# Transposes by DMA, the convolution on VectorE and the attention's gate product on GpSimd

### Which function is being tuned?

```python
shift, scale, gate = split(silu(c) @ w_ada + b_ada, 3)
h = rms_norm(x, norm_g) * (1 + scale) + shift
xl, gl, q, k, v, ga = split(h @ w_in)                # six parts of 512 columns
xl = causal_depthwise_conv(xl, conv_w, conv_b)       # width 4, each channel by itself
r = sigmoid(xl @ blockdiag(w_a) + b_a); i = sigmoid(xl @ blockdiag(w_i) + b_i)
a = exp(-8 * r * softplus(-lam))
y_lru = scan(h_t = a_t * h_{t-1} + sqrt(1 - a_t**2) * i_t * xl_t) * silu(gl)
# 8 heads of 64: q, k normalised per head; each query sees its own block of 256
# keys (causal) and the 3 past blocks with the highest q . mean(k)
y_att = moba_attention(rms_norm(q), rms_norm(k), v) * silu(ga)
out = x + gate * (concat(y_lru, y_att) @ w_out)
```

### What does the change do?

The transposes of HN and Y become transposing transfers issued by SP (`dma_start_transpose`), straight from SBUF to SBUF. HT and YA get two buffers, HN has two slots in place of four. VectorE scales and shifts HT in place. ScalarE reads the projection `zx` twice, once into XL as before, once scaled by the last tap into XC; VectorE adds the other three taps in three passes over XC. VectorE's division writes a tile of its own, FO (two buffers), and GpSimd multiplies FO by the gate GA into Y. The matrices DW and their load go. The weights of the output gate are loaded into free parts of KV in place of WO, so w_out can be loaded without waiting for them. All order strings are new, and SP has one of its own.

```diff
@@ TensorE
-            elif k == "tr":
...
-                        o = e.transpose(w16(st)[:, kk * 256 + u * 128:kk * 256 + u * 128 + 128],
-                                        HN[:, pair * 2 + u, (half * 4 + kk) * 128:(half * 4 + kk + 1) * 128], IDENT)
...
             elif k in ("zq", "zk", "zx", "zl"):
-                w.wait_ge(d_w, wn("tr", n, 3))
+                w.wait_ge(d_ht, (n, 1))
...
-            elif k == "cv":
...
-                for jj in range(4):
-                    o = e.matmul(wb(st)[:, :], DW[:, i * 4 + jj, :], XL[:, i % 2, jj:jj + 512], start=(jj == 0), stop=(jj == 3))
...
-            elif k == "yt":
...
-                        o = e.transpose(w16(st)[:, hp * 256 + qt * 128:hp * 256 + (qt + 1) * 128], Y[:, hp, qt, :], IDENT)
             elif k == "ou":
-                w.wait_ge(a_w, wn("yt", 0, B))
                 for c in range(4):
+                    w.wait_ge(ld_y[c], B)
@@ ScalarE
             elif k == "zx":
-                w.wait_ge(p_w, wn("cv", *xl_before(n, i)))
-                w.wait_ge(d_lru, ("tail",) + xl_before(n, i))
-                e.activation(XL[:, i % 2, 3:515], wb(st)[:, :], AF.Copy).then_inc(a_w.sem, a_w.tick(m))
+                w.wait_ge(d_lru, ("t0",) + xl_before(n, i))
+                e.activation(XL[:, i % 2, 3:515], wb(st)[:, :], AF.Copy).then_inc(a_lru.sem, a_lru.tick(("xl", n, i)))
             elif k == "cv":
-                e.activation(LS[i % 2]["XC"], wb(st)[:, :], AF.Identity, bias=PAR[:, P_CONVB + i:P_CONVB + i + 1]) \
+                e.activation(LS[i % 2]["XC"], W[m % 3][:, :], AF.Identity, bias=PAR[:, P_CONVB + i:P_CONVB + i + 1],
+                             scale=PAR[:, P_CONVW + i * 4 + 3:P_CONVW + i * 4 + 4]) \
-            elif k == "yt":
-                e.activation(YA[:].rearrange("p h n -> p (h n)"), w16(st)[:, :], AF.Copy).then_inc(a_w.sem, a_w.tick(m))
@@ VectorE
-            elif k == "tr":
...
-                    o = e.tensor_scalar(HT[:, kt, pair * 256:(pair + 1) * 256], w16(st)[:, kk * 256:(kk + 1) * 256],
-                                        AMOD[:, kt, s:s + 1], ADAF[:, kt, s:s + 1], ALU.mult, ALU.add)
+            elif k == "mo":
+                for u in (i * 2, i * 2 + 1):
+                    w.wait_ge(ld_h[u], (n, u))
+                for kt in range(8):
+                    h = HT[:, n % 2, kt, i * 256:(i + 1) * 256]
+                    o = e.tensor_scalar(h, h, AMOD[:, kt, n // 4:n // 4 + 1], ADAF[:, kt, n // 4:n // 4 + 1], ALU.mult, ALU.add)
+                o.then_inc(d_ht.sem, d_ht.tick((n, i)))
+            elif k in ("c2", "c1", "cv"):
+                t = {"c2": 2, "c1": 1, "cv": 0}[k]
...
+                e.scalar_tensor_tensor(XC, XL[:, i % 2, t:t + 512], PAR[:, P_CONVW + i * 4 + t:P_CONVW + i * 4 + t + 1], XC,
+                                       ALU.mult, ALU.add).then_inc(d_lru.sem, d_lru.tick(("t%d" % t, n, i)))
             elif k == "fin":
-                e.tensor_tensor(OT[:, 0:256].rearrange("p (a d) -> p a d", d=64), ov[:, :, 0:64], bcast(rd, [[1, 4], [0, 64]]),
+                w.wait_ge(g_y, H - 2)
+                e.tensor_tensor(FO[:, H % 2, :].rearrange("p (a d) -> p a d", d=64), ov[:, :, 0:64], bcast(rd, [[1, 4], [0, 64]]),
                                 ALU.mult).then_inc(d_ob.sem, d_ob.tick(H))
-                e.tensor_tensor(Y[:, hp, :, :], OT[:, 0:256].rearrange("p (q d) -> p q d", q=2),
-                                GA[:, (B % 2) * 2:(B % 2) * 2 + 2, hp * 128:(hp + 1) * 128], ALU.mult) \
@@ GpSimd
+            elif k == "fy":
+                w.wait_ge(d_ob, H)
+                w.wait_ge(d_w, wn("zg", B // 2, (B % 2) * 2 + 1))
+                w.wait_ge(ld_y[hp], B - 1)
+                e.tensor_tensor(Y[:, hp, :, :], FO[:, H % 2, :].rearrange("p (q d) -> p q d", q=2),
+                                GA[:, (B % 2) * 2:(B % 2) * 2 + 2, hp * 128:(hp + 1) * 128], ALU.mult) \
@@ SP
+            elif k == "ht":
+                w.wait_ge(d_hn, (n, i))
+                for z in ("zq", "zk", "zx", "zl"):
+                    w.wait_ge(p_w, wn(z, n - 2, 3))
...
+                e.dma_start_transpose(out=HT[:, n % 2, :, i * 128:(i + 1) * 128], in_=HN[:, i % 2, :]) \
+                    .then_inc(ld_h[i].sem, ld_h[i].tick((n, i)))
+            elif k == "yd":
+                w.wait_ge(g_y, i)
+                w.wait_ge(p_w, wn("ou", B - 2, 3))
+                e.dma_start_transpose(out=YA[:, B % 2, hp, :].rearrange("p (a q) -> p a q", a=2),
+                                      in_=Y[:, hp, :, :].rearrange("p a q -> p (a q)")).then_inc(ld_y[hp].sem, ld_y[hp].tick(B))
```

More of the change, by code:

```diff
@@ L85 @@
[L85 to L89, removed]
@@ new lines @@
+    "nonmmnionmmjnoffenmfnmmndnnmmdnnmbmmgnbbngmmhnkjmnicncmmenobnmmglnhgmnbnmminogjnnmmononhmmhbbnmmgnenmmncnmmhnbnm"
+    "mgnegnnhmmhjinmmnhcnmmknonmmnfnmmnonloimmjndnnmmdmnfnnmmononmmffnnmmonnmmonmmnenmmknnmmnnjimmndnmmnennlmmonmmnmn"
+    "dmmninnmmnbnnjmmfngmfnnmmhdmmnfnfmnbnnmmemmgnnbnbmmnijmnnmgengmhmnnmmnoijmmhbnnogbemnomngonmnmihnmmnjbncnhchegdb"
+    "mmgchchmjdniodnbogmbnbogmmnchoehbngcgbnmmhciehmmnnjgfbmminnhjbgdnnmmgooohcfhnfnmmodnfbnmmenmmgenmonhdmmnnjdcmnio"
+    "minnjbbngogmmohcbbgnmnhmenmgbhnmmnbmmggnnihbhemgbcgnjmnhdnhmmihnmjkcnnmfnonoldmmfnmmnonnmmfdnmmfndnnmmoneknmmbnm"
@@ new lines @@
+    "mncijnnmmgbmmnennommlnbgnmmnchnnmmoijnmmgnbnhmmognohbbngnmmcnnmmghenmmbnegnhnmmbimmnnghjdhnmminfhnjnmmkcnnmmonon"
+    "ldmmeonmmnnmmnmndnmmnonmmknnimmjnmnfmmnnenlmmnnmnmmnonmmnmnnmnmmnijnmommnnonmmnnmnmnmmnondnmmfmnnmnmmnnmmnfnmmnm"
+    "nnmmnnmmnmnonmmnonmmnnmnmmnmnnonooooo")
+ACT_ORDER = (
+    "aaaaaaccbbbbaabbbccmadmegegadddhijfhjfibkffmegcmcmhiembgbmmbjhijbkmbmegacmcfiegmhdbfmmhbjfijmfakmdmbmmmecgdamegd"
+    "mhmjbimmbhijbkbmcmbmbmcabegmcmmbimhfmdmmjegmdmlmmammhjikmfammffmmegmmddmbmmbbmmihmcjacegmmbmlmmbmhmjmimkmmbbmmae"
+    "mmgmmcbmmegmmimmhmcmammfmjmlhmmjimmdmdfmmkmmffmmammmmegmmmmimmhdmmjmemgmmmladmmhmmjbmimmffmmkdmmmffbmmegmmbabmmh"
+    "immemgmmmjhijbkmmbegmmammhmmbiccaegdbmmjccaidhjmdbkmbbmmcaegbcbmmhcegimmfbhmimbjdajkmcfmmfamdfbmmegmegmmadmidmcm"
+    "hjhmbibjkmmcbbmmaegmbmmbmhjbmegbcimmdmhmijmmcfklammdmmfmmadfmmdfmmegmmbmmchmmibmmegmmlbmmjcmmhimmbjmkmbbmmcmmegm"
+    "bmegmmbhmmidmmhfimmjmmcjlkmdmmmmmmegdmmmmhmmmjimmfmmmmmelgmmmmmmmhjmmimmmmmmkdmmmmmmmmffmmmmmmmmmmmmmmmm")
@@ new lines @@
+POOL_ORDER = (
+    "aaaaffaabcbcbcbaacbcbecbcdadabcdgdggdgbcdbcbcbcebgcgddabgcgbdcadbgcdggdbcabcbcbgdbcbccbcdabcdggdgagaddbcggdbcagd"
+    "bcbcbcgdbgacdbcbcdgdaggdadggdgdgabcddgbcabbccdbbcadcggabcgbcdddagdbcgbcggdbcbcdgbdcadggbbcacdagdbcggdgdagbcbcdbc"
+    "gbcdbcbacbcgbcddgagdgadgdbcgdgbcbcdbcdbcbgcbcgdbcdgdgdgddggdggddggdg")
+SP_ORDER = (
+    "bbbbaabaabbbeafaebcbacccabccccdeadbedcaecdecbcbaaddeecccbbcaadcccdcceeabbdecccdbaeadbabccdcecabeafbdedacccbceadc"
+    "dbeeccccafcbadcecbdaebacddebccecaccbabdebccdedcdccceeccccddceedecccdcdeecccdedd")
@@ L125, in rows @@
     qk = [("qk", H, g) for H in range(64) for g in range(G0[H], G0[H + 1])]
-    yt = [("yt", 0, B) for B in range(16)]
     ou = [("ou", B, x) for B in range(16) for x in range(4)]
-    pe = [ada, row("tr"), zqk, row("zv"), row("zg"), row("zx"), row("zl"), ss, bc, row("cv"), row("gr"), row("gi"), sel,
-          mt, qk, [("pv", H, g) for k, H, g in qk], yt, ou, gate]
+    pe = [ada, zqk, row("zv"), row("zg"), row("zx"), row("zl"), ss, bc, row("gr"), row("gi"), sel,
+          mt, qk, [("pv", H, g) for k, H, g in qk], ou, gate]
     act = [row("xl"), zqk, row("zv"), row("zg"), row("zx"), row("zl"), row("cv"), row("gr"), row("gi"), row("gx"),
-           [("sq", n, p) for n in range(NT) for p in range(2)], mt, yt, qk]
-    dve = [ada, row("xl"), row("xn"), row("tr"), zqk, ss, bc, [("km", n, i) for n, i in q_ if i >= 4], row("zx"), row("zl"),
-           row("zg"), row("cv"), row("gi"), row("s1"), row("s2"), row("s3"), sel,
+           [("sq", n, p) for n in range(NT) for p in range(2)], mt, qk]
+    dve = [ada, row("xl"), row("xn"), [("mo", n, p) for n in range(NT) for p in range(2)], zqk, ss, bc, [("km", n, i) for n, i in q_ if i >= 4], row("zx"), row("zl"),
+           row("zg"), row("c2"), row("c1"), row("cv"), row("gi"), row("s1"), row("s2"), row("s3"), sel,
            [("fin", 0, H) for H in range(64)], ou, gate]
-    pool = [row("xl"), ss, row("rx", q_), [("tri", H, G0[H + 1] - 1) for H in range(64)], [("ones", 0, 0), ("wo", 0, 0)]]
-    return pe, act, dve, pool
+    pool = [row("xl"), ss, row("rx", q_), [("tri", H, G0[H + 1] - 1) for H in range(64)], [("ones", 0, 0), ("ones", 0, 1)], [("wg", 0, 0), ("wo", 0, 0)],
+            [("fy", 0, H) for H in range(64)]]
+    sp = [row("xd", us[4:]), row("ht"), [("yd", 0, H) for H in range(64)], [("st", B, a) for B in range(16) for a in range(2)],
+          [("rl", B, a) for B in range(16) for a in range(2)], [("gl", 0, x) for x in range(3)]]
+    return pe, act, dve, pool, sp
 def orders():
     out = []
-    for order, row in zip((PE_ORDER, ACT_ORDER, DVE_ORDER, POOL_ORDER), rows()):
```

(164 more changed lines are left out.)

102 lines of the change are left out of this document (40 added, 62 removed).

### Where does the old version spend its time?

The page is one execution under the profiler, slowest core; times in us unless marked ns, Lnnn a source line. Parts: engine busy times, 40 slices in busy tenths (PEclk is TensorE's granted clock), DMA queues, the critical chain, the costliest instruction groups (busy, mean ns, idle before and its releaser), DMA issues.

```text
span 829.6 us, 20607 instructions; the slowest of 8 cores (825.7 to 829.6 us)
## 1 busy us (share of the span) xinstructions
PE 758.0 (91%) x7056; PEld 404.2 (49%) x7056; DVE 545.1 (66%) x1204; ACT 595.5 (72%) x781; POOL 275.8 (33%) x261
## 2 busy tenths in 40 slices
PE   0277899999999999999999999999999999999895
PEld 0233344545555555555555554545555555555452
DVE  0226587688877867667466788777778767546343
ACT  2113658766878787889899756778778797989970
POOL 9008124523650245211123445503651145111000
PEclk9999999999999999999999999999999999999997
DMA  8999914541203112231101313231203011120212
GB/s 176 174 200 176 132 52 86 119 153 53 78 27 128 27 50 80 75 106 53 53 26 45 110 31 114 87 128 53 77 27 103 27 53 53 30 74 27 78 41 113
DMA packets 24486, 68.33 MB, mean 82 GB/s; under 512 B 2241, under 2 KB 8513, under 8 KB 24386
## 3 DMA queue, kind: packets, MB, share of 16 engines
q1 hardware_dynamic: 14402, 51.55, 18.4%
q0 software_dynamic: 9984, 15.47, 12.8%
HBM read 65.70 MB, written 16.78 MB: 99 GB/s over the span
## 4 chain that ended last, share of the span: by engine, by line
PE 81%; DMA 6%; ACT 4%; DVE 3%; issue 3%; POOL 2%; another core or an unknown queue 0%; DVEq 0%; ACTq 0%; SPq 0%; POOLq 0%
PE W L367 24%; PE W L507 13%; PE W L392 11%; PE OB L487 9%; PE S L460 8%; DMA WI<-w_in 5%; PE S L466 4%; PE W L411 3%; ACT PT L595 2%; PE W L403 2%; PE W L359 2%; PE W L416 2%; PE W L422 1%; PE W L398 1%; PE W L496 1%
## 5 line engine op out<-in xcount | busy, mean ns | idle before, releaser
L367 PE MATMUL W<-HT,WI 128*128 128x512 bf16 x1024 | 240.6, 381 | 8.3 <-DMA WI<-w_in 6.3
L595 ACT ACTIVATE PT<-S 128x1024 bf16<-128x1024 f32 x224 | 222.5, 1023 | 29.1 <-PE S L466 19.1
L868 POOL TENSOR_TENSOR PT<-PT,CB 128x512 bf16<-128x512 bf16 x64 | 80.7, 1262 | 305.3 <-ACT PT L591 305.3
L856 POOL TENSOR_TENSOR RSC<-SM 128x8 bf16<-128x8 f32 x64 | 114.6, 1792 | 117.1 <-DVE SM L661 116.9
L367 PEld LDWEIGHTS W<-HT,WI 128*128 128x128 bf16 x1024 | 94.7, 98 | 114.3 <-issue 16.2
L487 PEld LDWEIGHTS OB<-KV,PT 128*128 128x128 bf16 x2176 | 90.4, 97 | 54.4 <-issue 31.4
L487 PE MATMUL OB<-KV,PT 128*128 128x65 bf16 x2176 | 108.5, 193 | 6.3 <-ACT PT L595 2.7
L392 PE MATMUL W<-WI,HT 128*128 128x512 bf16 x480 | 113.0, 379 | 0.2 <-ACT KV L536 0.2
L460 PE MATMUL S<-QR,KV 64*128 64x256 bf16 (+1 forms) x1152 | 101.0, 266 | 3.3 <-ACT PT L595 3.3
L656 DVE COPY TMP<-W 128x512 f32<-128x512 f32 x64 | 44.0, 689 | 43.1 <-ACT SQ L530 37.3
L507 PE MATMUL W<-WO,YL 128*128 128x512 bf16 x256 | 67.4, 387 | 1.5 <-ACT YA L582 1.3
(11 more groups left out here) (113 smaller groups left out, 1059.9 us busy)
## 6 DMA issues: line engine op xcount, KB each, us to landing
X<-x SPq DMA_DIRECT2D x63, 512.0 KB, 3.9
out<-X SPq DMA_DIRECT2D x32, 512.0 KB, 2.7
WI<-w_in POOLq DMA_DIRECT2D x5, 1024.0 KB, 58.0
KV<-w_ada POOLq DMA_DIRECT2D x8, 512.0 KB, 24.4
WO<-w_ada POOLq DMA_DIRECT2D x8, 256.0 KB, 78.7
WO<-w_out POOLq DMA_DIRECT2D x1, 2048.0 KB, 17.7
WI<-w_in POOLq DMA_DIRECT2D x8, 128.0 KB, 34.3
PT<-x SPq DMA_DIRECT2D x1, 512.0 KB, 23.3
```

The costliest lines, as they stand in the source:

```text
L367: o = e.matmul(wb(st)[:, :], WI[:, kt, ft * 128:(ft + 1) * 128], HT[:, kt, :], start=(kt == 0), stop=(kt == 7))
L595: e.activation(PT[:, g % 2, :], S[g % 2][:, :], AF.Exp).then_inc(a_ex.sem, a_ex.tick(g))
L856: e.tensor_tensor(RSC[:, c:c + 8], sm(S_SSQS + c, S_SSQS + c + 8), bcast(sm(S_NHALF), [[0, 8]]), ALU.pow).then_inc(g_rsc.sem, g_rsc.tick(( ...
L868: e.tensor_tensor(p, p, bcast(TRI, [[0, 2], [0, 2], [1, 128]]), ALU.mult).then_inc(g_tri.sem, g_tri.tick(H))
```

### What were the times without the change?

| | before |
|---|---|
| time, median of 3 runs | 831.27 us (831.18 to 832.2) |
| the profiled execution: time, span of its slowest core | 831.22 us, 829.6 us |
| TensorE matmul busy | 758.0 us (91%) |
| VectorE busy | 545.1 us (66%) |
| ScalarE busy | 595.5 us (72%) |
| GpSimd busy | 275.8 us (33%) |
| chain that ended last, by engine | PE 81%, DMA 6%, ACT 4%, DVE 3%, issue 3%, POOL 2% |
| load of 512 KB of x, from issue to landing | 3.9 us (median of 63) |
| mean granted TensorE clock of the core | 0.992 |

### What happened to the run time?

Slower: a run takes 4.9% more time than it did.

The changed kernel takes 872.12 us (median of 4 runs, 871.26 to 872.6) against 831.22 us: 1.049 times as long (95% interval 1.0472 to 1.0509), 40.9 us more. The comparisons leave out runs in which some cores were granted a lower clock than the others; of the fifth experiment's four runs two are left.

The account below looks back on a forecast made before the run. The prediction took TensorE to bound the kernel from 120 to 780 us. From 831 us it took off 63 us of TensorE work and added 20 us of new waits, giving 788 us, range 758 to 850 us.

Parts of the forecast that it names:

- Nearly all of it lies behind the start, where TensorE waits for weights anyway.: Start of the kernel: nearly all of the 63.4 us taken off TensorE was said to lie after it.
- The strongest way to the other side: DMA queue: slow transposing transfers fill its 90 us per 512 tokens, kernel ends near 900 us; slower overall had chance 0.26.
- So work taken from TensorE should come off the end.: From 120 to 780 us: TensorE, 98% busy, is the bound, so its relief shortens the kernel until another engine fills.
- The sum of 63.4 us: TensorE's relief: convolution matmuls 32.9 us, transposes of normalised input 20.7 and of gated attention output 9.8.
- VectorE at most 587 us: VectorE over the whole kernel: busy time rises from 545 to at most 587 us, 75% of a 780 us span.
- About 20 us of new waits: Charge of about 20 us added for engines in fixed order and a longer chain over VectorE passes and a transfer.
- all run at 75 to 85% in the middle: Middle of the changed kernel: VectorE, ScalarE and GpSimd each 75 to 85% busy, none passing TensorE's remaining 695 us.

Follow-up runs that it names:

- the fifth experiment: Changed kernel with TensorE transposing the first two tiles' HN, w_out loaded late and the first tile's order put back: 831.7 and 831.9 us against 831.01 before.

### Why was the prediction wrong?

The main cause of the 40.9 us is the start. There the transposing transfers run beside the weight loads and take 12.1 to 34.8 us each against 4.5 us later on, and ScalarE and VectorE, which work through fixed lists, stand behind them. The changed kernel is 54.4 us late when GpSimd masks its 16th block of exponentials (300.6 us against 246.3) and wins 13.6 us from there to the last. With the first two of eight tiles transposed by TensorE again, and all but one step of VectorE's list as changed, it took 837.9 us in place of 872.1; with the load of w_out and the order of the first tile put back too, 831.8 us, level with the kernel before. Against the forecast of 788 us, which had nothing for the start and 43 us won behind it, 54 of the missing 84 us lie in the start (counted to the 16th block) and 30 behind it.

Step by step:

- **"Nearly all of it lies behind the start, where TensorE waits for weights anyway."** This failed, and it cost most. As far as it goes it is right of the work taken away, but the step put what the change adds to the start at nothing, without a reason. It measured 54.4 us. Before, TensorE transposed the first tiles between the loads, at 22.5 and 42 us, and had 71.6 us of work done by 120 us; after, 21.5. The new transfer needs the DMA, which was already the full resource there (DMA share 0.97 and 1.12 in the first two stretches of 40 us before).
- **The strongest way to the other side: the queue of the transposes sets the pace, if the large ones take over 12 us and the small ones over 5.** The right suspect in the wrong place. From 200 us on they took 4.5 and 3.1 us (median), and the engines' waits for them come to 2.8 us on VectorE and 2.9 us on TensorE. Only in the start were the large ones over 12 us, and the kernel ended between the forecast and the 900 us of this way.
- **"So work taken from TensorE should come off the end."** This failed too. In the kernel before, with three of four convolution matmuls left out and nothing put elsewhere, TensorE worked 18.1 us less and the kernel ended 4.5 us sooner (826.54 us). A busy share of 98% did not mean that what is taken from TensorE comes off the end: a quarter of it did, and TensorE waited for the rest.
- **The sum of 63.4 us, 32.9 for the convolution, 20.7 and 9.8 for the transposes.** Mis-sized: busy time fell by 38.0 us, from 758.0 to 720.0. Busy times of one engine's groups must not be added, contrary to what was said of the table of before: the 22 groups of TensorE's matmuls before add up to 928.7 us, while the engine was busy 758.0, so groups overlap. By that ratio 63.4 would be an estimated 52 us; the rest of the difference was not worked out.
- **VectorE at most 587 us.** Nearly right: 591.6 us, with 835 ns for a pass over XC in place of 734. It cost little: with two of the three passes cut to one column, VectorE worked 40.1 us less and the kernel ended 4.7 us sooner (833.2 against 837.9 us).
- **About 20 us of new waits, for a fixed order and longer chains.** Near in size, but in part by luck: from 200 to 780 us TensorE was idle 10.1 us before (580 less 569.9) and 26.1 us after (580 less 553.9), 16 us more. With three of four convolution matmuls left out and nothing put elsewhere, so without a longer chain, it was already idle 20.5 us there, 10.4 more.
- **That "all run at 75 to 85% in the middle".** Misread for GpSimd, which worked 40 and 46 us of the two stretches of 100 us shown of before, and 49 and 55 after. ScalarE's free share there is 18 to 26%, and not 20 to 25.

What is not settled: with the start put back the first mask still comes 15 us later than in the kernel before. The trace points to the order of TensorE's list, which has the second tile's transposes ahead of that mask, and to a lower granted clock (0.74 against 0.93), but no run moved them. Nor was it isolated which chain takes up the relief of TensorE in the middle; two of VectorE's three convolution passes are worth 4.7 us, and GpSimd's gate product was not tested by itself.

### What carries over to other kernels?

Before moving work to the DMA, look at the DMA share of every stretch in which that work will run, above all the first one, where weights load; keep the old way there, and the new one where the queues are quiet. Here that brought the kernel back to level, and no further. Don't read a busy share near 100% as a price: take some of the engine's work away in an experiment and see what comes off the end. And don't add up the busy times of TensorE's groups; compare the engine's total.

### What did the runs show of the hardware?

- From 200 to 780 us a transposing transfer of 128x1024 bf16 (256 KB) landed after 4.5 us, one of 128x256 (64 KB) after 3.1 us and a load of 512 KB of x after 4.2 us. These times hold waiting too. The queue's packets, megabytes and share of the 16 engines' time in that stretch, before and after, say more:

```profile
q1 hardware_dynamic: 10080, 36.70, 18.8%
```

```profile
q1 hardware_dynamic: 48434, 46.42, 30.3%
```

  The plain transfers are 70 of 512 KB before and 71 after; the rest after is 9.2 MB of transposes. By the share of before, the transposes took an estimated 2.4 times as much engine time for each byte. The Trainium skill, "Advanced Engine Details and Errata", section "X-Bar Transpose (TRN2)", says that transposes are as fast as regular DMAs. For the time of a byte this case's trace does not agree.
- The transposes are made of small pieces: packets rose from 24,486 to 76,470, those under 512 bytes from 2,241 to 54,353, that is 52,112 more for 384 blocks of 128x128 (32 x 8 of HN, 64 x 2 of Y), about 136 a block or some 1,090 for one transfer of HN. Beside the weight loads this transfer took 12.1 to 34.8 us, and with 2 MB less of load beside it the second tile's scaling started 13 us earlier. The Trainium skill, "DMA: Bandwidth & Descriptors", section "Queues, rings and completion order", says that each DMA engine takes turns between the queues that have work, one packet at a time. If the profile's packets are the ones meant there, many small ones would wait beside large ones. No run here separates the number of packets from the bytes.
- TensorE's granted clock was 0.82 from 40 to 80 us and 0.67 from 80 to 120 us in the changed kernel, where it worked 6.5 and 10.5 of 40 us; before it was 0.96 and 1.00 there. These are means of stretches between its two levels, 1.2 and 2.4 GHz. So long waits cost once more behind them: eight projection matmuls took 3.62 us at 121.8 us, after 29 us of waiting, at a granted clock of 0.50, and 1.89 us at 86.0 us, at 1.00.
- Some passes over SBUF took longer on VectorE after the change, others did not: the conversion of XC to bf16 took 648 ns on average against 452 before, though neither its shape nor its types changed, while a multiply-add of 128x512 took 738 ns in both. GpSimd's product lay between 661 and 1580 ns. No run isolates why.
